# Recurrence: b of one direction and k of the other turned in alternation, in two portions around the cross products

## The chip, the cores and the metric

One core of a Trainium2 chip runs the whole layer in one launch. The metric is the device time in microseconds (us) of one execution; the kernel before was timed three times, and the median counts. A profile of one execution shows every instruction of the engines: TensorE (PE; its weight loads are listed as PEld), VectorE (DVE), ScalarE (ACT), GpSimd (POOL) and SyncE (SP, which issues transfers).

## The reference

One encoder layer over 2048 tokens of width 1024, in float32. What the change touches is the RWKV-7 recurrence of group A: 8 heads of 64, run over the tokens forwards and backwards.

```python
def rwkv7_step(S, inp):
    r, w, k, v, a, b = inp
    sa = jnp.einsum('dbhvk,dbhk->dbhv', S, a)
    S = S * w[..., None, :] + sa[..., None] * b[..., None, :] + v[..., :, None] * k[..., None, :]
    y = jnp.einsum('dbhvk,dbhk->dbhv', S, r)
    return S, y
...
    xs = (dirs(shared(heads(r))), dirs(heads(decay)), dirs(heads(kd)),
          dirs(shared(heads(v))), dirs(shared(-kk)), dirs(b))
    S0 = jnp.zeros((N_DIRS, B, H, N, N), jnp.float32)
    _, y = lax.scan(rwkv7_step, S0, xs)
```

Around it stand the input projection, banded attention, the output projection and a gated feed-forward part with a convolution; these are untouched.

## The kernel before, in words

The recurrence (`recurrence_block`, from L1076) doesn't step token by token. It cuts the 2048 tokens into 32 chunks of 64 and does each chunk with matmuls, both directions (d = 0, 1) side by side. A tile holds 8 heads as 4 units of 128 partitions, two heads to a unit, in partitions 0 to 63 and 64 to 127 (`HALVES`). So most matmuls are 64 x 64 and come in pairs, one for each half: rows 0 to 63 of the array into columns 0 to 63, and rows 64 to 127 into columns 64 to 127. These are two of the four 64 x 64 quadrants of the array, the diagonal ones.

The work is software-pipelined over slots (`for c in SLOTS`, L1414 on TensorE). In the slot of chunk c, TensorE goes through a fixed list of stages, each for direction 0 and then direction 1: x of chunk c (L1308), ak of chunk c+1, u, rb of c+1, the state products h (L1325, full 128 rows into 64 columns), y, then for chunk c+1 the turning of b (`tok_b_part`, L1360) and of k (`tok_part`, L1370), `cross` (L1394), for chunk c+8 `gram` (L1384), and for chunk c+1 `corner` (L1404).

Turning is a matmul with the identity: b and k of the chunk, which lie with channels on the partitions, are put into PSUM with tokens on the partitions. For each unit and half, b goes to the same half of the PSUM partitions (the diagonal quadrants), k to the other half (the off-diagonal ones). Both of a direction share a PSUM tile (`bank[d][3]`), and k of a direction waits for b of it (`tok_b`, L1371). ScalarE copies that tile to `rec_toks` (`tok_copy`, L1458, waiting for `tok`, L1459); the state products of the next slot read it.

`cross` and `corner` put together the solved 32-wide triangular blocks of a chunk: cross is copied from PSUM by ScalarE (`cross_copy`, L1490, to `rec_low`), and corner reads that copy; VectorE adds the corner to `rec_Z` (`merge`, L1619). Cross needs the blocks spread by ScalarE (`spread`, L1464, to `rec_Z` and `rec_side`) and the PSUM tile of the last y copied out (`y_copy`, L1476).

Nothing reorders this: each engine goes through its own written list, and waits on semaphores that the others count up. ScalarE's list of a slot (L1500) is x and u copies, spread, decay, y copies, `tok_copy`, growth (`growth`, L1452, for chunk c+9), cross copies, gram copies, each for both directions. Where chunk c+1 is a multiple of 4 ("fresh", L1502), its blocks have only just been solved, and spread stands behind the y copies instead of in front of decay. Growth ends with the slot that prepares chunk 23, gram with the one that prepares chunk 24.

Of the kernel before, what the change touches and what calls it, by code (L numbers as in the profile page):

```python
# [21 lines left out]
RU = RW // P  # L22
# [3 lines left out]
NCH = T // L  # L26
# [1049 lines left out]
def recurrence_block(nc, K):  # L1076
# [15 lines left out]
    LAG = 8  # L1092
    RING = LAG + 1
# [8 lines left out]
    with ExitStack() as ctx:  # L1102
        def sb(n, *s):
            return [ctx.enter_context(nc.sbuf_tensor(f"rec_{n}{d}", [P, *s], F32)) for d in range(2)]
# [4 lines left out]
        S = {}  # L1109
        for n in ("in_even", "in_odd", "v_even", "v_odd", "y_even", "y_odd", "raw_even", "raw_odd", "kept_even",  # L1110
                  "kept_odd",
                  "dec", "grow", "g_copied", "x_copied", "u_copied", "m_copied", "tok_copied", "v_copied", "y_copied",
                  "spread", "ar", "diag_a", "diag_b", "ak_masked", "rb_masked", "h_added", "h_decayed",
                  "merged", "b", "k", "gram", "cross", "corner", "x", "u", "h", "ak", "rb", "tok_b", "tok", "y", "v"):
            S[n] = [ctx.enter_context(nc.semaphore(f"rec_{n}{d}")) for d in range(2)]
        G = {n: ctx.enter_context(nc.semaphore("rec_" + n)) for n in
             ("init", "dec_set", "mask_in", "turned", "solved", "returned", "step", "eye_zero", "eye_set", "first_quarter_in")}
# [6 lines left out]
        bt = sb("b", RING, RU, L)  # L1124
        kt = sb("k", RING, RU, L)
# [3 lines left out]
        rb = sb("rb", 2, RU, L)  # L1129
# [19 lines left out]
        bank = [[ctx.enter_context(nc.psum_tensor(f"rec_bank{j}{d}", [P, RU, P], F32)) for j in range(4)]  # L1149
                for d in range(2)]  # L1150
# [12 lines left out]
        HALVES = [slice(0, 64), slice(64, 128)]  # L1163
        DIRS = range(2)

        def done(eng, name, d, n):

            if n > 0:
                eng.wait_ge(S[name][d], n)
# [33 lines left out]
        with nc.Block() as block:  # L1203
# [84 lines left out]
            def _(pe):  # L1288
                ident = K.const("ident")
# [67 lines left out]
                    each(bank[d][2][:, :, 0:L], bt[d][:, c % RING], ar[d][:, c % RING, :, L:]).then_inc(  # L1357
                        S["rb"][d], 1)

                def tok_b_part(c, d):  # L1360
                    done(pe, "v_copied", d, NCH // 2)
                    done(pe, "tok_copied", d, c)
                    to = bank[d][3].rearrange("p u (j t) -> p u j t", j=2)
                    for u in range(RU):
                        for h, rows in enumerate(HALVES):
                            mm = pe.matmul(to[rows, u, h], bt[d][rows, c % RING, u], ident[rows, rows], start=True,
                                           stop=True)
                    mm.then_inc(S["tok_b"][d], 1)

                def tok_part(c, d):  # L1370
                    done(pe, "tok_b", d, c + 1)  # L1371
                    to = bank[d][3].rearrange("p u (j t) -> p u j t", j=2)
                    for u in range(RU):
                        for h, rows in enumerate(HALVES):
                            mm = pe.matmul(to[HALVES[1 - h], u, h], kt[d][rows, c % RING, u], ident[rows, rows],
                                           start=True, stop=True)
                    mm.then_inc(S["tok"][d], 1)

                def v_part(r, d):
                    done(pe, "v_copied", d, r - 1)  # L1380
                    done(pe, parity("raw", r), d, 16 * (r // 2 + 1))
                    turned(bank[d][3 - r % 2 * 3][:, :, 0:L], raw_v(d, r)).then_inc(S["v"][d], 1)
# [31 lines left out]
                for c in SLOTS:  # L1414
                    now, ahead, front = live(c), live(c + 1), live(c + LAG)
                    for go, stage, n in ((now, x_part, c), (ahead, ak_part, c + 1), (now, u_part, c),
                                         (ahead, rb_part, c + 1), (now and c < NCH - 1, h_part, c),
                                         (now, y_part, c), (ahead, tok_b_part, c + 1), (ahead, tok_part, c + 1),
                                         (ahead, cross, c + 1), (front, gram, c + LAG),
                                         (ahead, corner, c + 1)):  # L1420
                        if go:
                            for d in DIRS:
                                stage(n, d)
                    for r in turns(c):
                        for d in DIRS:
                            v_part(r, d)

            @block.scalar
            def _(act):
# [26 lines left out]
                                         scale=KAPPA).then_inc(S["grow"][d], 1)  # L1456

                def tok_copy(c, d):  # L1458
                    done(act, "tok", d, c + 1)  # L1459
                    done(act, "h", d, c)  # L1460
                    copy(toks[d][:, :, :, :], bank[d][3].rearrange("p u (j t) -> p u j t", j=2)).then_inc(
                        S["tok_copied"][d], 1)
# [37 lines left out]
                for c in SLOTS:  # L1500
                    now, ahead, front, after = live(c), live(c + 1), live(c + LAG), live(c + LAG + 1)
# [1412 lines left out]
def phases(nc, K):  # L2914
# [42 lines left out]
    K.a_raw = right.enter_context(hold("up_a_raw", [P, 2, KD, P], F32, "right"))  # L2957
    hold_a(right, 1, "right")
    recurrence_block(nc, K)
    K.inv = [right.enter_context(hold(f"inv{n}", [P, NT], F32, "right")) for n in range(TN)]  # L2960
    K.early.close()
# [80 lines left out]
```

## Time and profile before

| | us |
|---|---|
| three timed runs | 3059.34, 3061.29, 3065.22 |
| median | 3061.29 |
| span of the profiled execution (first to last instruction) | 3048.9 |
| TensorE busy in it | 2789.9 (92%) |
| VectorE, ScalarE, GpSimd busy | 2058.0, 1363.4, 665.4 |
| recurrence, TensorE busy from 1100 to 1290 us | 183.35 of 190 |

The profiled execution's own time is its span and the 12 us or so that lie around every execution, start and end of the launch. Busy shares are of the whole span; the recurrence is about one sixth of it. An idle time in front of an instruction is put down to what ended last before it; "issue" means that the profile shows nothing that the engine waited for. A fp32 matmul of the program shows as two MATMUL records, each with its weight load. In a timeline, "x26" merges 26 records of one kind that follow one another, and its duration runs from the first start to the last end, so ends of one row overlap starts of the next.

### The profile page before, as it was taken

What the parts mean: (1) busy time and instruction counts of PE and PEld (TensorE: products, weight loads), DVE (VectorE), ACT (ScalarE), POOL (GpSimd) and SP (SyncE); (2) the same over time, 40 slices, a digit from 0 to 9 for tenths busy, and PEclk for the clock granted to TensorE, in tenths of its full rate; (3) what the DMA queues carried; (4) which work ended last, traced back from release to release, by engine and by line L of the source; (5) the groups of instructions that cost most, each with busy time, mean ns of one, the idle gap of its engine ahead of it and who ended that gap; (6) DMA issues with size and microseconds to landing.
All of it is one profiled execution on the core that took longest, in us unless ns stands there. A gap on an engine that the chain in (4) does not pass through costs nothing. (4 is left out here: it accounts for less than half of the span.)

```text
span 3048.9 us, 62296 instructions
## 1 busy us (share of the span) xinstructions
PE 2789.9 (92%) x24610; PEld 2226.5 (73%) x24610; DVE 2058.0 (68%) x3096; ACT 1363.4 (45%) x2618; POOL 665.4 (22%) x843
## 2 busy tenths in 40 slices
PE   7889989998659999996999789999799999799999
PEld 4655578884459999994667678888588888588887
DVE  6867623235586666634446878888888888587786
ACT  4547711116635555543244434455444454344443
POOL 5447700000037787721232000000000000000000
PEclk9999999999869999998999899999899999899999
DMA  4432222324794444334654132222122221726401
GB/s 131 149 94 50 49 80 68 77 55 162 286 285 148 139 144 143 95 110 160 193 176 152 68 116 77 83 83 80 56 83 80 83 77 66 278 98 225 158 28 56
DMA packets 302490, 361.25 MB, mean 118 GB/s; under 512 B 119977, under 2 KB 202409, under 8 KB 302082
## 3 DMA queue, kind: packets, MB, share of 16 engines
q1 hardware_dynamic: 297314, 352.01, 35.6%
q10 hardware_dynamic: 4896, 5.38, 0.5%
q8 instruction: 192, 3.15, 0.4%
q14 instruction: 88, 0.72, 0.1%
HBM read 254.16 MB, written 103.14 MB: 117 GB/s over the span
## 5 line engine op out<-in xcount | busy, mean ns | idle before, releaser
L99 PE MATMUL up_p<-up_b_hi,up_a_hi 128*128 128x512 f32 x1232 | 490.3, 398 | 43.2 <-ACT inv L2295 23.3
L100 PE MATMUL up_p<-up_b_lo,up_a_hi 128*128 128x512 f32 x1232 | 490.1, 398 | 0.0
L101 PE MATMUL up_p<-up_b_hi,up_a_lo 128*128 128x512 f32 x1232 | 489.6, 397 | 0.0
L99 PEld LDWEIGHTS up_p<-up_b_hi,up_a_hi 128*128 128x128 f32 x1232 | 233.7, 190 | 103.7 <-ACT inv L2295 24.6
L100 PEld LDWEIGHTS up_p<-up_b_lo,up_a_hi 128*128 128x128 f32 x1232 | 233.6, 190 | 56.0
L101 PEld LDWEIGHTS up_p<-up_b_hi,up_a_lo 128*128 128x128 f32 x1232 | 233.5, 189 | 55.4
L2738 ACT CAST down_a_hi<-down_a 128x512 fp32r<-128x512 f32 x154 | 96.0, 623 | 259.5 <-PE down_p_x L101 143.4
L2250 ACT CAST up_a_hi<-up_a_sum 128x512 fp32r<-128x512 f32 x132 | 81.4, 617 | 224.3 <-DVE up_a_sum L2409 147.3
L2753 DVE TENSOR_TENSOR down_a_lo<-down_a,down_a_hi 128x512 fp32r<-128x512 f32 x154 | 106.3, 690 | 97.5 <-ACT down_a_hi L2738 97.5
L2320 ACT ACTIVATE up_con<-up_raw,vecs_sb 128x1023 f32<-128x1023 f32 (+1 forms) x88 | 109.7, 1246 | 127.4 <-DVE up_raw L2479 83.9
L2485 DVE SCALAR_TENSOR_TENSOR up_con<-up_raw,vecs_sb,up_con 128x1023 f32<-128x1023 f32 (+1 forms) x88 | 113.1, 1285 | 65.9 <-ACT up_con L2320 65.9
L99 PE MATMUL down_p_x<-down_b_hi,down_a_hi 128*128 128x512 f32 x352 | 138.3, 393 | 19.8 <-DVE down_b_lo L2755 19.7
L776 ACT COPY rwkv_project_raw_pad<-p_rwkv 128x512 f32<-128x512 f32 x56 | 32.9, 588 | 255.0 <-PE p_rwkv L93 255.0
L815 DVE TENSOR_SCALAR rwkv_project_mix<-rwkv_project_raw_pad,rwkv_project_keep 128x2048 f32<-128x2048 f32 x13 | 16.7, 1287 | 191.3 <-ACT rwkv_project_raw_pad L776 191.3
L100 PE MATMUL down_p_x<-down_b_lo,down_a_hi 128*128 128x512 f32 x352 | 137.5, 391 | 0.0
L101 PE MATMUL down_p_x<-down_b_hi,down_a_lo 128*128 128x512 f32 x352 | 137.5, 391 | 0.0
L595 POOL TENSOR_SCALAR attention_prob<-attention_prob,attention_inv 128x384 f32<-128x384 f32 (+1 forms) x96 | 116.9, 1233 | 58.6 <-DVE attention_inv L662 58.6
L2417 DVE TENSOR_TENSOR up_a_lo<-up_a_raw,up_a_hi 128x512 fp32r<-128x512 f32 x174 | 119.1, 685 | 12.8 <-ACT up_a_hi L2250 12.8
L1200 POOL TENSOR_TENSOR rec_V<-rec_V,rec_part 128x31 f32<-128x31 f32 (+15 forms) x217 | 120.0, 553 | 17.0
L91 PE MATMUL mix_p_out<-mix_hi,mix_w_hi 128*128 128x512 f32 x256 | 110.4, 431 | 13.8 <-DVE mix_lo L1985 13.8
L1196 POOL TENSOR_TENSOR rec_part<-rec_W,rec_V 128x31 f32<-128x31 f32 (+15 forms) x217 | 117.4, 541 | 21.8 <-issue 5.6
L2417 DVE TENSOR_TENSOR up_a_lo<-up_a_sum,up_a_hi 128x512 fp32r<-128x512 f32 x132 | 91.4, 693 | 42.1 <-ACT up_a_hi L2250 32.9
(298 smaller groups left out, 7356.9 us busy)
## 6 DMA issues: line engine op xcount, KB each, us to landing
up_a_raw<-in_w_up SPq DMA_DIRECT2D x172, 256.0 KB, 2.7
rec_inp<-gate_chunks SPq DMA_DIRECT2D x64, 512.0 KB, 3.7
down_a<-in_w_down SPq DMA_DIRECT2D x88, 256.0 KB, 8.7
down_b<-act_out SPq DMA_DIRECT2D x88, 256.0 KB, 9.0
first_w<-in_w_attn SPq DMA_DIRECT2D x24, 512.0 KB, 3.5
rkv_chunks<-rwkv_project_mix SPq DMA_DIRECT2D x12, 1024.0 KB, 6.5
gate_chunks<-gates_out SPq DMA_DIRECT2D x3, 4096.0 KB, 12.2
act_out<-up_con SPq DMA_DIRECT2D x22, 512.5 KB, 2.6
```

What stands on the lines that cost most here:

```text
L91: pe.matmul(out, w_hi, x_hi, start=start, stop=False)
L99: pe.matmul(out, w_hi, x_hi, start=start, stop=False, skip_group_check=True)
L100: pe.matmul(out, w_hi, x_lo, start=False, stop=False, skip_group_check=True)
L101: return pe.matmul(out, w_lo, x_hi, start=False, stop=stop, skip_group_check=True)
L595: ops.tensor_scalar(prob[:, i % PB, lo:hi], prob[:, i % PB, lo:hi], inv[:, b % 2, h:h + 1], None, ALU.mult).then_inc(S[name], 1)
L1196: ops.tensor_tensor(product, W[:, below, b].unsqueeze(2).to_broadcast([P, n, b + 1]), V[:, b, cols].unsqueeze(1).to_broadcast([P, n, b + 1 ...
L1200: op = ops.tensor_tensor(V[:, below, cols], V[:, below, cols], product, ALU.add)
L2320: nc.scalar.activation(con[:, half, 0:count(g)], raw[:, half, cols(g)], ACT.Identity, scale=cw(1, half, g), bias=cb(half, g)).then_inc(S[f ...
L2417: tt(K.a_lo[i][:, :, :], of, f32(K.a_hi[i][:, :, :]), sub).then_inc(S[f"a_lo{i}"], 1)
L2485: stt(out=to, in0=raw[:, half, cols(g, -1)], scalar=cw(0, half, g), in1=to, op0=ALU.mult, op1=ALU.add).then_inc(S[f"tap1_{c}"], 1)
L2738: nc.scalar.copy(a_hi[:, s % 2], a_operand(i, k)).then_inc(S["a_hi"], 1)
L2753: tt(a_lo[:, s % 2], a_operand(i, k), a_hi[:, s % 2].bitcast(F32), sub).then_inc(S["a_lo"], 1)
```

## The change

`tok_b_part` and `tok_part` become one function, `tok_parts(c, b)`: it turns b of direction `b` and k of the other direction, unit by unit: two matmuls of b (both halves), two of k, and so on over the four units. It is called twice in a slot: with b = 0 ahead of the two cross products, with b = 1 behind them. The second call waits for the first to be through, since it writes the same PSUM tiles. Semaphore `tok` becomes `tok_k`; ScalarE's copy waits for `tok_b` and `tok_k` of its direction. ScalarE's order of work is not touched.

```diff
-                def tok_b_part(c, d):
-                    done(pe, "v_copied", d, NCH // 2)
-                    done(pe, "tok_copied", d, c)
-                    to = bank[d][3].rearrange("p u (j t) -> p u j t", j=2)
+                def tok_parts(c, b):
+
+                    k = 1 - b
+                    done(pe, "v_copied", b, NCH // 2)
+                    done(pe, "v_copied", k, NCH // 2)
+                    done(pe, "tok_copied", b, c)
+                    done(pe, "tok_copied", k, c)
+                    if b:
+                        done(pe, "tok_b", k, c + 1)
+                        done(pe, "tok_k", b, c + 1)
+                    to = [bank[d][3].rearrange("p u (j t) -> p u j t", j=2) for d in DIRS]
                     for u in range(RU):
                         for h, rows in enumerate(HALVES):
-                            mm = pe.matmul(to[rows, u, h], bt[d][rows, c % RING, u], ident[rows, rows], start=True,
-                                           stop=True)
-                    mm.then_inc(S["tok_b"][d], 1)
-
-                def tok_part(c, d):
-                    done(pe, "tok_b", d, c + 1)
-                    to = bank[d][3].rearrange("p u (j t) -> p u j t", j=2)
-                    for u in range(RU):
+                            mm_b = pe.matmul(to[b][rows, u, h], bt[b][rows, c % RING, u], ident[rows, rows],
+                                             start=True, stop=True)
+                        if u == RU - 1:
+                            mm_b.then_inc(S["tok_b"][b], 1)
                         for h, rows in enumerate(HALVES):
-                            mm = pe.matmul(to[HALVES[1 - h], u, h], kt[d][rows, c % RING, u], ident[rows, rows],
-                                           start=True, stop=True)
-                    mm.then_inc(S["tok"][d], 1)
+                            mm_k = pe.matmul(to[k][HALVES[1 - h], u, h], kt[k][rows, c % RING, u], ident[rows, rows],
+                                             start=True, stop=True)
+                        if u == RU - 1:
+                            mm_k.then_inc(S["tok_k"][k], 1)
...
-                                         (now, y_part, c), (ahead, tok_b_part, c + 1), (ahead, tok_part, c + 1),
-                                         (ahead, cross, c + 1), (front, gram, c + LAG),
-                                         (ahead, corner, c + 1)):
+                                         (now, y_part, c)):
+                        if go:
+                            for d in DIRS:
+                                stage(n, d)
+                    if ahead:
+                        tok_parts(c + 1, 0)
+                        for d in DIRS:
+                            cross(c + 1, d)
+                        tok_parts(c + 1, 1)
+                    for go, stage, n in ((front, gram, c + LAG), (ahead, corner, c + 1)):
                         if go:
                             for d in DIRS:
                                 stage(n, d)
...
                 def tok_copy(c, d):
-                    done(act, "tok", d, c + 1)
+                    done(act, "tok_b", d, c + 1)
+                    done(act, "tok_k", d, c + 1)
                     done(act, "h", d, c)
```

On TensorE, from the turning to the corner of one slot, in the kernel before (the last digit of a name is the direction; `rec_bank30` is the PSUM tile of direction 0 for b and k; side, Z and g are of cross, ar and b of gram, low of corner):

```order
L1366 MATMUL rec_bank30<-consts_sb,rec_b0 64x64 x8
L1366 MATMUL rec_bank31<-consts_sb,rec_b1 64x64 x8
L1375 MATMUL rec_bank30<-consts_sb,rec_k0 64x64 x8
L1375 MATMUL rec_bank31<-consts_sb,rec_k1 64x64 x8
L1294 MATMUL rec_bank10<-rec_side0,rec_g0 64x32 x8
L1294 MATMUL rec_bank11<-rec_Z1,rec_g1 64x32 x8
L1294 MATMUL rec_bank20<-rec_ar0,rec_b0 64x64 x8
L1294 MATMUL rec_bank21<-rec_b1,rec_ar1 64x64 x8
L1294 MATMUL rec_bank10<-rec_Z0,rec_low0 64x32 x8
```

The same place on TensorE in the changed kernel (each pair of turning rows stands four times, shown once):

```order
L1373 MATMUL rec_bank30<-consts_sb,rec_b0 64x64 x2
L1378 MATMUL rec_bank31<-consts_sb,rec_k1 64x64 x2
...
L1294 MATMUL rec_bank10<-rec_side0,rec_g0 64x32 x8
L1294 MATMUL rec_bank11<-rec_Z1,rec_g1 64x32 x8
L1373 MATMUL rec_bank31<-consts_sb,rec_b1 64x64 x2
L1378 MATMUL rec_bank30<-consts_sb,rec_k0 64x64 x2
...
L1294 MATMUL rec_bank20<-rec_ar0,rec_b0 64x64 x8
L1294 MATMUL rec_bank21<-rec_b1,rec_ar1 64x64 x8
L1294 MATMUL rec_bank10<-rec_Z0,rec_low0 64x32 x8
```

So k of direction 0 and b of direction 1 have moved behind the cross products; the count of matmuls is the same.

On ScalarE, in a fresh slot of the changed kernel, from the y copies to the gram copies (the order is that of the kernel before):

```order
L1491 COPY rec_ys0<-rec_bank10 128x256
L1491 COPY rec_ys1<-rec_bank11 128x256
L1483 ACTIVATE rec_Z0<-rec_upper,rec_masks 128x4x32 x2
L1485 ACTIVATE rec_side0<-rec_lower,rec_masks 128x4x32
L1483 ACTIVATE rec_Z1<-rec_lower,rec_masks 128x4x32 x2
L1485 ACTIVATE rec_side1<-rec_upper,rec_masks 128x4x32
L1473 COPY rec_toks0<-rec_bank30 128x512
L1473 COPY rec_toks1<-rec_bank31 128x512
L1466 ACTIVATE rec_grow0<-rec_inp 128x256
L1466 ACTIVATE rec_grow1<-rec_inp 128x256
L1505 COPY rec_low0<-rec_bank10 128x4x32
L1505 COPY rec_low1<-rec_bank11 128x4x32
```

Nothing moved here: the copies of the crosses still stand behind the token copies and growth. In other slots the four rows of `rec_Z` and `rec_side` stand further ahead.

## Rows read from the trace of the kernel before

**Rows 1.** the page's head, its busy line of TensorE, and the instruction queue

```profile
span 3048.9 us, 62296 instructions
...
PE 2789.9 (92%) x24610; PEld 2226.5 (73%) x24610; DVE 2058.0 (68%) x3096; ACT 1363.4 (45%) x2618; POOL 665.4 (22%) x843
...
q8 instruction: 192, 3.15, 0.4%
```

**Rows 2.** stretches: us, busy us (instructions) of each engine, granted clock, DMA

```profile
1100.00:1290.00 190.00, 183.35 (x5696) 178.65 (x5698) 123.96 (x263) 99.08 (x300) 149.06 (x257) 1.00 0.42 124
```

**Rows 3.** timeline of TensorE, slot of chunk 14: start us, us, operation, records

```profile
1125.57 0.93 PE L1366 MATMUL rec_bank<-consts_sb,rec_b 64*64 64x64 f32 x26
...
1126.38 0.22 PE L1375 MATMUL rec_bank<-consts_sb,rec_k 64*64 64x64 f32 x1
1126.39 0.22 PE L1366 MATMUL rec_bank<-consts_sb,rec_b 64*64 64x64 f32 x1
...
1128.11 0.68 PE L1294 MATMUL rec_bank<-rec_ar,rec_b 64*64 64x64 f32 x16
...
1129.06 0.64 PE L1294 MATMUL rec_bank<-rec_Z,rec_low 64*64 64x32 f32 x16
```

**Rows 4.** timeline of ScalarE, the same slot (in brackets: idle before it)

```profile
1125.78 0.37 ACT L1479 COPY rec_ys<-rec_bank 128x256 f32<-128x256 f32 x1 [1.02 <-PE rec_bank L1345]
1127.01 1.07 ACT L1461 COPY rec_toks<-rec_bank 128x512 f32<-128x512 f32 x2 [0.85 <-PE rec_bank L1375]
...
1128.59 0.43 ACT L1493 COPY rec_low<-rec_bank 128x128 f32<-128x128 f32 x2
```

**Rows 5.** timeline of ScalarE, slot of chunk 12 (fresh)

```profile
1098.10 1.04 ACT L1461 COPY rec_toks<-rec_bank 128x512 f32<-128x512 f32 x2
```

**Rows 6.** timeline of TensorE, the same fresh slot

```profile
1095.81 0.22 PE L1366 MATMUL rec_bank<-consts_sb,rec_b 64*64 64x64 f32 x1
...
1098.25 0.66 PE L1294 MATMUL rec_bank<-rec_Z,rec_g 64*64 64x32 f32 x16 [0.22 <-ACT rec_side L1473]
...
1099.97 0.65 PE L1294 MATMUL rec_bank<-rec_Z,rec_low 64*64 64x32 f32 x16
```

**Rows 7.** timeline of TensorE, slot of chunk 29 (no growth, no gram)

```profile
1351.10 0.92 PE L1366 MATMUL rec_bank<-consts_sb,rec_b 64*64 64x64 f32 x26
...
1353.84 0.66 PE L1294 MATMUL rec_bank<-rec_Z,rec_low 64*64 64x32 f32 x16
```

**Rows 8.** timeline of ScalarE, the same late slot

```profile
1352.54 1.07 ACT L1461 COPY rec_toks<-rec_bank 128x512 f32<-128x512 f32 x2 [0.85 <-PE rec_bank L1375]
```

**Rows 9.** timeline of TensorE before the turning of chunk 14: u, rb, h, y

```profile
1119.67 1.10 PE L1294 MATMUL rec_bank<-rec_xs,rec_Z 64*64 64x64 f32 x32
1120.61 1.10 PE L1294 MATMUL rec_bank<-rec_ar,rec_b 64*64 64x64 f32 x32
1121.64 1.15 PE L1331 MATMUL rec_bank<-rec_stacked,rec_toks 128*64 128x64 f32 x32
1122.72 0.33 PE L1294 MATMUL rec_bank<-rec_akrk,rec_vtok 64*64 64x64 f32 x4
```

**Rows 10.** waits in the recurrence, 915 to 1392: us in total, times, longest

```profile
ACT rec_toks L1461 <- PE rec_bank L1375: 26.2, 27, 3.9
...
PE rec_bank L1294 <- issue: 11.4, 20, 1.7
...
PEld rec_bank L1294 <- ACT rec_low L1493: 3.0, 11, 0.6
```

**Rows 11.** stretches around the drop of the clock, columns as in rows 2

```profile
990.80:994.20 3.40, 2.33 (x79) 2.24 (x77) 1.62 (x6) 1.48 (x7) 3.17 (x6) 1.00 0.32 97
1303.60:1307.00 3.40, 0.98 (x38) 0.98 (x40) 0.00 (x0) 0.26 (x1) 3.09 (x5) 1.00 1.09 351
1307.00:1317.20 10.20, 10.14 (x186) 10.11 (x180) 0.58 (x2) 2.35 (x6) 8.87 (x18) 0.50 0.39 110
```

**Rows 12.** line of the token copies: count, ns min/median/max

```profile
L1461 ACT COPY rec_toks<-rec_bank x64: 562/586/592, 915.0 to 1379.5; 128x512 f32<-128x512 f32 x64
```

More of the change, by code:

```diff
@@ L1113, in recurrence_block @@
                   "spread", "ar", "diag_a", "diag_b", "ak_masked", "rb_masked", "h_added", "h_decayed",
-                  "merged", "b", "k", "gram", "cross", "corner", "x", "u", "h", "ak", "rb", "tok_b", "tok", "y", "v"):
+                  "merged", "b", "k", "gram", "cross", "corner", "x", "u", "h", "ak", "rb", "tok_b", "tok_k", "y", "v"):
             S[n] = [ctx.enter_context(nc.semaphore(f"rec_{n}{d}")) for d in range(2)]
```

## The prediction

> **What bounds the kernel now.** I read the page first: TensorE is busy in 2789.9 of a span of 3048.9 us, but spread over stages with different limits [rows 1]. The three timed runs have a median of 3061.29 us, so 12.4 us lie around the profiled span, and I carry them along unchanged. The change touches only the recurrence, which runs to about 1392 us, so the windows came next: from 1100 to 1290 TensorE is busy 183.35 of 190 us at full clock, ScalarE only 99.08, VectorE 123.96 [rows 2]. TensorE works off its slots in order, so the question is whether something that TensorE needs comes late after the change. For that I read one slot on TensorE and the same slot on ScalarE.
>
> Take the slot that prepares chunk 14, and count from its first turning matmul, 1125.57 [rows 3]. Each program matmul is two records, so a portion of the change, 16 matmuls, is 32 records. After b, k and the two crosses the first gram starts at +2.54 and the corner products at +3.49. On ScalarE [rows 4] the copy of y of direction 1 starts at +0.21, the token copies at +1.44 (after 0.85 us in which ScalarE waited for k), the copies of the crosses (`rec_low`) at +3.02. The corner needs `rec_low`, and ScalarE takes its work strictly in the order written: token copies, growth, cross copies. So the corner hangs on the first token copy although it doesn't use it. In this slot that chain is done just as TensorE comes out of the grams (32 records at 29 ns from 1128.11: 1129.05, and the corner starts at 1129.06): little slack.
>
> How long that chain is when TensorE does wait for it is seen in a slot whose solved blocks are fresh (chunks 4, 8, ... 28). In chunk 12 the spreads stand in front of the token copies, which start, without a wait, at 1098.10 [rows 5]; the corner starts at 1099.97 [rows 6], later than cross and grams need (1098.25 + 0.46 + 0.94 = 1099.65), so TensorE did wait. So it is 1.87 us from the first token copy to the corner. In the last slots, which have no growth and no gram, it is 1352.54 to 1353.84 = 1.30 us [rows 7, 8]; there it sets the corner already, at +2.74, since nothing lies between cross and corner.
>
> **The change part by part.** The number of matmuls stays: 64 records of turning per slot. What moves is the order: b of direction 0 with k of direction 1, the crosses, then b of direction 1 with k of direction 0, then the grams. ScalarE's order stays.
>
> TensorE's side. One pair of 64-row quadrants gives 32 records in 0.94 us (1119.67 to 1120.61) [rows 9], 29 ns each. b uses the two diagonal quadrants, k the two others. Before, the two overlap only for a moment: at 1126.38 and 1126.39 k and b start beside one another [rows 3]. That the four work together at the pair's pace is thus shown for a few records only; for a portion of 32 records I bound it by 0.47 us (all four at full pace) and 0.94 us (no overlap). I take 0.5, near the lower end, because the rows show both kinds starting within 10 ns, and because the state products, two column halves that share all 128 rows, also pass 32 records in 1.08 us (1121.64 to 1122.72, drain included) [rows 9].
>
> Here a rule speaks against this. The Trainium skill (TensorE: Matmul & The Clock Gate, section "Part 3: Packing small matmuls — row/col tiling") says that a weight load runs beside matmuls in flight only where it goes to another row group; b and k of one unit share their rows. By that rule a portion would take about the 0.94 us. The state products, which share their rows too, don't show such a loss.
>
> Waits: the portions bring ten semaphores per slot instead of six. The second portion's waits for the first are long met, as two crosses lie between. Each portion's waits cost between nothing and the 0.14 us by which the y products start later than the state products' 0.94 us allow (1121.64 + 0.94 to 1122.72) [rows 9]; I have 0.03 in each 0.5.
>
> So the grams can start at 0.5 + 0.94 + 0.5 = +1.94 instead of +2.54, a gain of 0.6 us of TensorE's stream if nothing else decided.
>
> ScalarE's side. The token copy of direction 0 needs b (first portion) and k (now in the second). A copy starts 0.21 us after the first matmul of the stage that follows (y, above), so it starts at 1.94 + 0.21 = +2.15 instead of +1.44: 0.71 later. Queued behind it are the second token copy, growth and the cross copies; the crosses themselves are done half a microsecond earlier than those copies can begin. Then:
> - Ordinary slots with growth: corner at 2.15 + 1.87 = +4.02 instead of +3.49, 0.53 later. Chunks 1 to 23 have growth, five of them are fresh: 18 x 0.53 = 9.5 us.
> - Fresh slots with growth (4, 8, 12, 16, 20): the second cross waits for the spread until +2.44 (1098.25, with ScalarE's `rec_side` as releaser) [rows 6] and takes 16 x 29 ns = 0.46; before, the turning stood ahead of that wait and was hidden by it, now the second portion stands behind it in TensorE's order: 2.44 + 0.46 + 0.5 = +3.40, token copy at +3.61 instead of +2.29, 1.32 later. 5 x 1.32 = 6.6 us.
> - Ordinary last slots (25 to 27, 29 to 31): the corner moves with the token copy, 6 x 0.71 = 4.3 us.
> - Fresh last slots (24, 28): 2 x 1.32 = 2.6 us.
> - Chunk 0 is prepared before the loop proper, where the values come late anyway: nothing.
>
> Sum 23.0 us. After the corner comes the next x at once, and all later slots hang on it, so this goes to the end in full, but for what pauses swallow. TensorE has 11.4 us of idle time in 20 pauses with no releaser in the recurrence [rows 10]. The page has 192 packets on the instruction queue [rows 1], and two times 24610 instructions of TensorE in 192 packets are 256 each; I read the pauses as waiting for the next packet. A wait at the corner gives that packet time, so I let a third of the pauses go: -4 us. Net +19 us.
>
> A longer pause could also lower the clock. It did so once: TensorE was all but idle from 1303.6 to 1307.0, busy 0.98 us, and 10.2 us at 0.50 of the clock followed, which is 1.2 GHz; from 990.8 to 994.2, with pauses of 1.07 us in sum, it kept 1.00 [rows 11]. The new wait at the corner is about 1.2 us (from grams' end, near +2.87, to +4.02), so I expect no drop, and leave 5 us for one (half of its 10.2 us) in the range.
>
> Forecast: 3061.3 + 19 = 3080 us; own range 3070 to 3093 (portions of 0.47 to 0.6 us, pauses that swallow nothing or all of 11 us).
>
> **Rivals.**
> - *The quadrants don't overlap.* Each portion takes 0.94: grams at +2.82, token copy at +3.03, 1.59 later. Ordinary: corner at +4.90, 18 x 1.41 = 25.4; fresh 7 x 1.76 = 12.3; last 6 x 1.59 = 9.5; less 6 for pauses: +41, 3102 us. For: no row with more than a few records in all four. Against: those records, and the state products.
> - *k runs ahead.* In [rows 3] TensorE starts k while b records that stand ahead of it are outstanding. If it does so with k of direction 0 during the crosses, the first token copy starts before +1.67, and the second alone, which needs b of direction 1 on the crosses' own quadrants, decides, at +2.15. The chain from there is 0.48 shorter (1.07 us for both copies [rows 4], 0.59 for one [rows 12]): 1.39, or 0.82 without growth. Ordinary: corner at +3.54, 18 x 0.05 = 0.9; last 6 x 0.23 = 1.4; fresh 7 x 0.84 = 5.9; less 4: +4, 3065 us, no change that can be told. It decides from the point where k is 0.5 us ahead of its place. Against: the head start that the rows show is smaller, k at 1126.38 where b's 32 records would be through at 1125.57 + 0.94 = 1126.51.
> - *The pauses already cover it.* If the instruction packets rather than ScalarE set the slot, the later copies fall into pauses, and TensorE's 0.6 us less counts in the 18 ordinary slots: -10.8, with the fresh ones at nothing: 3050 us. Against: only 20 pauses in 31 slots, while ScalarE's chain is in every one.
>
> **How the numbers follow.** Forecast 0.63, no overlap 0.13, k ahead 0.16, pauses 0.08. Below 0.2% (6 us) a measurement of this kernel can't tell a change from none. Faster by more: the pauses, 0.07. Same: most of k ahead and the rim of the pauses' case, 0.12. Slower: 0.81. The range runs from 3063 (k ahead mostly left out below) to 3104 (no overlap inside).
>
> **What would show it.** In the profile after: records of b and k alternating at about 15 ns each; the token copies at about +2.15 in ordinary slots, and ScalarE's wait for k in front of them grown from 26.2 us in 27 waits [rows 10] to over 40; a new wait of TensorE for `rec_low` of over 10 us in total against 3.0 now [rows 10]; fresh slots lengthened most. Wrong it would be if the corner starts where the grams end, or if a portion takes 0.9 us.

## The result

The changed kernel takes 3084.01 us (median of 4 runs, 3081.90 to 3086.97), the kernel before 3062.35 us (the three runs above and one more): by the medians 21.7 us slower. The ratio of the two is put at 1.0064, 95% interval 1.0052 to 1.0077, which is somewhat less, 19.6 us (16 to 24). The forecast was 3080 us, 19 more than its own base.

First a correction to the text ahead. The profiled execution of the changed kernel took 3082.77 us with a span of 3081.0, so only 1.8 us lie around a span, not 12. The profiled execution of the kernel before was simply a quick one, quicker than every timed run (its span of 3048.9 makes some 3051 us; its 23 runs in the first set of experiments lie between 3054.9 and 3071.3). Differences between single profiles below therefore say where time went, and only medians say how much.

The page of the changed kernel (beside [rows 1]):

```profile
span 3081.0 us, 62394 instructions
...
PE 2775.0 (90%) x24610; PEld 2207.6 (72%) x24610; DVE 2062.1 (67%) x3096; ACT 1358.3 (44%) x2618; POOL 662.8 (22%) x843
```

As many matmuls as before, and TensorE is even busy 14.9 us less. Its waits in the recurrence, from 915 to 1425 (beside [rows 10]: us in total, times, longest):

```profile
ACT rec_toks L1473 <- PE rec_bank L1378: 50.3, 25, 3.5
PEld rec_bank L1294 <- ACT rec_low L1505: 33.0, 26, 1.6
PE rec_bank L1294 <- ACT rec_low L1505: 29.4, 26, 1.4
...
PE rec_bank L1294 <- ACT rec_side L1485: 14.9, 15, 7.5
PE rec_bank L1294 <- issue: 12.5, 14, 1.4
...
PE rec_bank L1345 <- issue: 4.3, 4, 1.7
```

ScalarE's wait for k has grown from 26.2 to 50.3 us, and TensorE's matmuls now wait 29.4 us in 26 slots for `rec_low`, the copies of the cross products, where they waited 0.5 us before (the weight loads' wait for it went from 3.0 to 33.0 us). Of the 14.9 us for `rec_side`, 7.5 are one wait, in front of the first cross of all; the other 14 waits stand in the seven fresh slots. Busy less and waiting more in sum: TensorE lost its lead to ScalarE.

The slot of chunk 14 on TensorE (beside [rows 3]), with the alternation at its start and the wait at its end:

```profile
1138.90 0.27 PE L1378 MATMUL rec_bank<-consts_sb,rec_k 64*64 64x64 f32 x2
1138.95 0.22 PE L1345 MATMUL rec_bank<-rec_rb,rec_stacked 64*64 64x64 f32 x2
1139.01 0.22 PE L1373 MATMUL rec_bank<-consts_sb,rec_b 64*64 64x64 f32 x1
1139.01 0.22 PE L1378 MATMUL rec_bank<-consts_sb,rec_k 64*64 64x64 f32 x1
1139.02 0.22 PE L1373 MATMUL rec_bank<-consts_sb,rec_b 64*64 64x64 f32 x1
1139.02 0.22 PE L1378 MATMUL rec_bank<-consts_sb,rec_k 64*64 64x64 f32 x1
...
1139.42 0.23 PE L1373 MATMUL rec_bank<-consts_sb,rec_b 64*64 64x64 f32 x2
1139.47 0.61 PE L1294 MATMUL rec_bank<-rec_side,rec_g 64*64 64x32 f32 x16
...
1140.47 0.54 PE L1373 MATMUL rec_bank<-consts_sb,rec_b 64*64 64x64 f32 x5
1140.74 0.27 PE L1378 MATMUL rec_bank<-consts_sb,rec_k 64*64 64x64 f32 x2
...
1141.13 0.57 PE L1294 MATMUL rec_bank<-rec_ar,rec_b 64*64 64x64 f32 x14
...
1143.34 0.66 PE L1294 MATMUL rec_bank<-rec_Z,rec_low 64*64 64x32 f32 x16 [1.11 <-ACT rec_low L1505]
```

Two records of b and two of k start within 0.02 us. The first portion lasts from 1138.90 to the cross at 1139.47, 0.57 us, the first 0.1 of it beside the last products of y; from 1139.01 on it is 30 records in 0.44 us (the row before the cross, 1139.42, is the last), 14.5 ns each. In the second portion no record starts for some 0.2 us (to 1140.74). The grams begin near 1141.1, +2.2 from the first turning record, and behind them TensorE stands idle for 1.11 us: the corner comes at +4.44, before at +3.49. The same slot on ScalarE (beside [rows 4]):

```profile
1139.22 0.37 ACT L1491 COPY rec_ys<-rec_bank 128x256 f32<-128x256 f32 x1 [1.03 <-PE rec_bank L1345]
1141.44 1.07 ACT L1473 COPY rec_toks<-rec_bank 128x512 f32<-128x512 f32 x2 [1.84 <-PE rec_bank L1378]
1142.40 0.73 ACT L1466 ACTIVATE rec_grow<-rec_inp 128x256 f32<-128x256 f32 x2
1143.02 0.43 ACT L1505 COPY rec_low<-rec_bank 128x128 f32<-128x128 f32 x2
```

After the copy of y it now waits 1.84 us for k; before, 0.85. From the first token copy to the corner it is 1143.34 - 1141.44 = 1.90 us, with nothing idle between.

The fresh slot of chunk 12 on TensorE (beside [rows 6]), and on ScalarE the copy of y and the token copies (beside [rows 5]):

```profile
1109.29 0.65 PE L1294 MATMUL rec_bank<-rec_side,rec_g 64*64 64x32 f32 x16 [0.88 <-ACT rec_side L1485]
1110.16 0.60 PE L1294 MATMUL rec_bank<-rec_Z,rec_g 64*64 64x32 f32 x14 [0.22 <-ACT rec_side L1485]
1110.57 0.27 PE L1378 MATMUL rec_bank<-consts_sb,rec_k 64*64 64x64 f32 x2
...
1113.36 0.66 PE L1294 MATMUL rec_bank<-rec_Z,rec_low 64*64 64x32 f32 x16 [0.62 <-ACT rec_low L1505]
```

```profile
1107.98 0.37 ACT L1491 COPY rec_ys<-rec_bank 128x256 f32<-128x256 f32 x1 [1.61 <-PE rec_bank L1345]
...
1111.46 1.07 ACT L1473 COPY rec_toks<-rec_bank 128x512 f32<-128x512 f32 x2 [1.35 <-issue]
```

Here the crosses, earlier by one portion, run into the wait for the spread (0.88 and 0.22 us), and the second portion stands behind it: token copy at +3.79 from the first turning record (1107.67), corner at +5.69; before, +4.16.

A late slot, chunk 29 (beside [rows 7, 8]), whose first turning record is at 1378.10:

```profile
1381.68 0.66 PE L1294 MATMUL rec_bank<-rec_Z,rec_low 64*64 64x32 f32 x16 [1.45 <-ACT rec_low L1505]
```

```profile
1378.41 0.37 ACT L1491 COPY rec_ys<-rec_bank 128x256 f32<-128x256 f32 x1 [1.03 <-PE rec_bank L1345]
1380.38 1.07 ACT L1473 COPY rec_toks<-rec_bank 128x512 f32<-128x512 f32 x2 [1.60 <-PE rec_bank L1378]
```

Corner at +3.58 (before +2.74), 1.30 us behind the token copy as before, and TensorE idle for 1.45 us.

The first cross and the first corner of all, those of chunk 0, in the kernel before and in the changed one:

```profile
914.26 1.06 PE L1294 MATMUL rec_bank<-rec_side,rec_g 64*64 64x32 f32 x16 [4.79 <-ACT rec_side L1473]
...
917.75 1.01 PE L1294 MATMUL rec_bank<-rec_Z,rec_low 64*64 64x32 f32 x16
```

```profile
919.46 1.06 PE L1294 MATMUL rec_bank<-rec_side,rec_g 64*64 64x32 f32 x16 [7.48 <-ACT rec_side L1485]
...
924.38 0.66 PE L1294 MATMUL rec_bank<-rec_Z,rec_low 64*64 64x32 f32 x16 [0.75 <-ACT rec_low L1505]
```

Here too the second portion stands behind a wait for the spread: the corner comes 4.9 us behind the cross instead of 3.5.

### The profile page after: what moved, and what is told of

It is laid out like the page before. It is cut to its first block and busy times, and to the rows that moved or that the text cites. A ratio compares the mean times of both kernels' runs of the same rounds, so it can differ in the third digit from the quotient of the medians.

```text
span 3081.0 us, 62394 instructions
## 1 busy us (share of the span) xinstructions
PE 2775.0 (90%) x24610; PEld 2207.6 (72%) x24610; DVE 2062.1 (67%) x3096; ACT 1358.3 (44%) x2618; POOL 662.8 (22%) x843
## 3 DMA queue, kind: packets, MB, share of 16 engines
q10 hardware_dynamic: 4896, 5.38, 0.5%
## 5 line engine op out<-in xcount | busy, mean ns | idle before, releaser
L815 DVE TENSOR_SCALAR rwkv_project_mix<-rwkv_project_raw_pad,rwkv_project_keep 128x2048 f32<-128x2048 f32 x13 | 16.7, 1287 | 190.1 <-ACT rwkv_project_raw_pad L776 190.1
## 6 DMA issues: line engine op xcount, KB each, us to landing
gate_chunks<-gates_out SPq DMA_DIRECT2D x3, 4096.0 KB, 12.2
```

## The experiments

The theory to test: ScalarE's order, with token copies and growth ahead of the cross copies, holds the corner. Its rival: TensorE's own side, that is its waits, its pauses and the split into portions. "Pauses" below are the rows of TensorE's matmuls with "issue" as releaser, added up over the recurrence; "waits" of the last column are wait instructions of TensorE in the compiled program. Pauses and waits are of one profile each. The runs were made in four sets, each with runs of the kernel before (medians 3062.35, 3065.10, 3065.28 and 3063.47 us), so a difference between medians of two sets is uncertain by some 3 us; where that matters, the difference of the ratios stands beside it.

| kernel | median us | ratio to before, 95% | pauses us | matmuls' wait for rec_low us | waits |
|---|---|---|---|---|---|
| before | 3062.4 to 3065.3 | 1 | 15.6 | 0.5 | 1534 |
| after (the change) | 3084.01 | 1.0052 to 1.0077 | 21.1 | 29.4 | 1630 |
| act_cross_first | 3071.61 | 1.0014 to 1.0036 | 42.0 | 0 | 1630 |
| before_cross_first | 3064.51 | 0.9989 to 1.0013 | 23.1 | 0 | 1534 |
| both_ahead_of_cross | 3076.60 | 1.0035 to 1.0072 | 29.8 | 3.9 | 1630 |
| not_alternated | 3090.37 | 1.0074 to 1.0106 | 16.5 | 31.8 | 1630 |
| k_mostly_left_out | 3065.75 | 0.9989 to 1.0013 | 21.1 | 0 | 1630 |
| after_late_wait_inline | 3086.44 | 1.0042 to 1.0083 | 22.9 | 27.6 | 1630 |
| before_fewer_waits | 3053.09 | 0.9935 to 0.9969 | 17.8 | 0.5 | 1220 |
| cross_first_fewer_waits | 3061.55 | 0.9975 to 0.9996 | 29.7 | 0 | 1253 |
| before_more_waits | 3082.11 | 1.0042 to 1.0072 | 35.1 | 0.5 | 1850 |
| after_fewer_waits | 3075.97 | 1.0029 to 1.0064 | 16.7 | 31.9 | 1253 |
| ahead_cross_first_fewer | 3059.27 | 0.9976 to 0.9999 | 22.2 | 0 | 1253 |

**Cross copies first on ScalarE**, in the changed kernel (act_cross_first) and in the kernel before (before_cross_first):

```diff
-(ahead and fresh, spread, c + 1), (ahead, tok_copy, c + 1),
-(after, growth, c + LAG + 1), (ahead, cross_copy, c + 1),
+(ahead and fresh, spread, c + 1), (ahead, cross_copy, c + 1),
+(ahead, tok_copy, c + 1), (after, growth, c + LAG + 1),
```

> The changed kernel with one edit on ScalarE: in a slot the cross copies stand ahead of the token copies and growth. Theory (the loss is ScalarE's order: token copies wait for the second portion and hold back the cross copies that the corner needs): the corner comes right behind the grams; ordinary slots 0.6 us shorter than in the kernel before, last slots 0.8, fresh slots about equal, -15 us in sum, of which pauses for instructions take a third or more back: 3050 to 3056, faster than the kernel before. Rival (the loss is on TensorE itself: ten semaphores instead of six, the second portion waiting for the first): nothing changes, 3080 to 3087.

> The kernel before with the same edit on ScalarE alone. Theory: in ordinary slots TensorE comes out of the grams just when the cross copies are done, so nothing is won there; fresh slots 0.3 us and last slots 0.2 us shorter, -3 us in sum: 3056 to 3062. If the order on ScalarE were worth as much without the change on TensorE, it would be 3050 or less.

In the kernel before, the order makes no difference; in the changed one it is worth 12.4 us (3084.01 to 3071.61; 12 by the ratios). So the wait at the corner is ScalarE's order, and it hardly exists before the change (0.5 us). But 12.4 is less than the 21.7 lost and far less than expected. The waits of act_cross_first, 915 to 1425, show what came in its place:

```profile
PE rec_bank L1294 <- issue: 27.3, 32, 2.3
PE rec_bank L1294 <- ACT rec_side L1485: 14.6, 15, 7.5
PE rec_bank L1345 <- issue: 7.3, 7, 2.1
```

No row for `rec_low` is left, but the pauses without a releaser have doubled, 21.1 to 42.0 us. I read them as having lain inside the wait at the corner; what these two profiles show is the exchange itself, 29.4 us of the one for 20.9 us of the other.

**The portions put back, and the alternation undone.** both_ahead_of_cross turns both portions before the crosses; not_alternated keeps the portions around the crosses, but each first turns all of b and then all of k.

```diff
                     if ahead:
                         tok_parts(c + 1, 0)
+                        tok_parts(c + 1, 1)
                         for d in DIRS:
                             cross(c + 1, d)
-                        tok_parts(c + 1, 1)
```

```diff
-                        if u == RU - 1:
-                            mm_b.then_inc(S["tok_b"][b], 1)
+                    mm_b.then_inc(S["tok_b"][b], 1)
+                    for u in range(RU):
...
```

> The changed kernel with both portions ahead of the two crosses (quadrants still alternated, ScalarE as in both kernels). Theory: the position behind the crosses is what costs; the token copies start near +1.6 again, corner as in the kernel before in all kinds of slots: 3058 to 3067, the loss is gone. Rival (TensorE's waits): the second portion now waits openly for the first, 0.3 us more per slot than in the changed kernel: 3085 to 3095.

> The changed kernel, but inside a portion all of b and then all of k (same two portions around the crosses, same waits). Theory: a portion takes about 0.74 us instead of 0.46 (k overlaps the end of b by some 0.18), the second portion ends 0.56 us later and the token copies and the corner with it: 31 x 0.56 = 17 us on top of the changed kernel, a third back from pauses: 3092 to 3101. If the four quadrants side by side were worth nothing: 3084 as the changed kernel.

The alternation itself gains: without it the split kernel is 6.4 us slower still (8 by the ratios), somewhat less than expected. The portions around the crosses cost 7.4 us (3084.01 against 3076.60), but only 3 by the ratios, whose intervals overlap, so the times alone don't settle this; the matmuls' wait for `rec_low` falls from 29.4 to 3.9 us. And yet the kernel with the alternation alone stays 11.5 us behind the kernel before (16 by the ratio), where I had expected no more than some 2. Its waits say where part of that is:

```profile
PE rec_bank L1294 <- issue: 20.9, 27, 2.9
PE rec_bank L1373 <- PE rec_bank L1378: 8.1, 31, 0.3
...
PE rec_bank L1294 <- ACT rec_low L1505: 3.9, 11, 0.5
```

With no crosses between them, the second portion waits 0.26 us for the first in every one of 31 slots, 8.1 us, which the crosses between the portions had hidden. So little of the alternation is left: from the copy of y to the first cross it is 1.17 us (median of the slots that are not fresh), in the kernel before 1.28.

**k left out for three of four units** of act_cross_first, to see whether instruction supply sets the pauses.

```diff
-                        for h, rows in enumerate(HALVES):
+                        for h, rows in enumerate(HALVES if u == RU - 1 else ()):
                             mm_k = pe.matmul(to[k][HALVES[1 - h], u, h], ...)
```

> The alternated kernel with the cross products' copies first on ScalarE, and k turned for the last of the four units alone: k's other 24 matmuls in a half slot's list of instructions are left out of each portion (48 fewer TensorE instructions a slot, of some 907), so the output isn't the reference's; everything that waits for k waits at the same place as before. Rival (TensorE's diagonal chain of waits and the copies behind it set the slot, and the pauses only fill time that would be waited anyway): the time stays at 3068 to 3075 us, as the copies still come at the same semaphores; at most the matmuls' own 0.35 us a slot goes if TensorE is busy without a wait there.

Neither expectation holds: 5.9 us less (7 by the ratios), not 24 and not nothing. The pauses did fall by half:

```profile
PE rec_bank L1294 <- issue: 15.7, 23, 2.1
PE rec_bank L1373 <- issue: 2.8, 4, 1.5
```

and the recurrence of the profiled execution (first to last of the state products) fell from 465.8 to 450.3 us. Some of it was given back elsewhere: in these two profiles the stretches ahead of the recurrence and behind it, which the edit doesn't touch, are 3.3 and 7.4 us longer. The mean granted clock of its ten runs is 0.9590, that of act_cross_first's twelve 0.9606; at two levels of 1 and 0.5 that is about 2 x 0.0016 x 3070 = 10 us more at the lower one, worth 5 us (an estimate). So the number of instructions bears on the pauses, but the time doesn't follow it in proportion.

That the pauses have to do with instruction packets rests on three counts. In act_cross_first the pauses between 1121 and 1176 stand 255, 513, 256, 256, 255, 257, 255, 513 and 512 TensorE instructions apart, all near multiples of 256. And leaving out 2 x 768 instructions of matmul took the page's packets from 192 to 186:

```profile
q8 instruction: 186, 3.05, 0.4%
```

Last, the packets themselves are in the trace. Between the first corner and the last, each of the 51 pauses of act_cross_first ends 1.1 to 1.7 us after a packet of the instruction queue (q8) has landed, though packets come only every 4.2 us (median); so does each of the 25 in the kernel before and of the 25 in the changed one. So a pause is the wait for the next 256 instructions.

**The other order of two waits on ScalarE** (after_late_wait_inline).

```diff
-                    done(act, "tok_b", d, c + 1)
-                    done(act, "tok_k", d, c + 1)
+                    for name in ("tok_k", "tok_b") if d == 0 else ("tok_b", "tok_k"):
+                        done(act, name, d, c + 1)
```

> The changed kernel with ScalarE's two waits ahead of the token copy in the other order for the direction whose k comes last, so that the wait that ends last is in the copy itself and not in an instruction of its own ahead of it. After the change that copy began 0.42 us behind the last turning of k, before it 0.26. Theory (ScalarE's order holds the corner, so each 0.1 us on the token copy is one on the corner): 31 slots x 0.1 to 0.16 us = 3 to 5 us less than the changed kernel, 3079 to 3081 us. Rival (the 0.42 us come from the copy's other waits, or the corner is held elsewhere): no difference, 3083 to 3086 us.

No difference (ratio 1.0063, the changed kernel's 1.0064): the idea that a tenth of a microsecond before the token copy lies in the order of its waits falls.

**Waits left out and added.** A list remembers what each engine has waited for already, and drops repeats, on all engines (the first diff; in the kernel before, the changed one, act_cross_first, and last in a kernel with both portions ahead of the crosses and the cross copies first); before_more_waits repeats waits long met ahead of b (the second).

```diff
-            if n > 0:
+            if n > waited.get((id(eng), name, d), 0):
+                waited[id(eng), name, d] = n
                 eng.wait_ge(S[name][d], n)
```

```diff
                     done(pe, "tok_copied", d, c)
+                    for _ in range(5):
+                        done(pe, "v_copied", d, NCH // 2)
+                        done(pe, "tok_copied", d, c)
```

> The kernel before, with every wait left out that the same engine has already made for the same count or a higher one: some 140 wait instructions fewer on TensorE over the program, most of them in the recurrence. Theory of instruction supply and of waits as instructions of their own: 140 x 16 ns = 2 us less if they only count as instructions, up to 140 x 50 ns = 7 us less if each holds TensorE's sequencer where nothing hides it: 3055 to 3063 us, 2 to 7 us below the kernel before. Rival (what is queued behind such a wait is in TensorE's queue already): no difference.

> The alternated kernel with the cross products' copies first on ScalarE, with the same waits left out (some 80 fewer on TensorE). Theory of instruction supply: the pauses, 41.6 us there, fall by 1 to 4 us, and the time to 3066 to 3071 us. Rival: no difference, 3071 to 3074 us.

(The counts of 140 and 80 in these two were of groups in a listing. In the compiled programs it is 314 and 377 instructions.)

> The kernel before with ten more waits that have long been met ahead of each direction's turning of b: in the compiled program 316 more wait instructions on TensorE (1850 instead of 1534), as many more as before_fewer_waits had fewer (1220), and nothing else changed. Theory (a met wait that is an instruction of its own costs TensorE's queue 27 to 39 ns: -12.2 us for 314 fewer there, -10.1 us for 377 fewer in the alternated kernel): 8 to 13 us slower than the kernel before, 3073 to 3078 us; the change's 96 more waits then cost 2.6 to 3.7 us of its 19 to 22. Rival (those waits were dear for where they stood, and met waits in a row cost next to nothing): within 3 us of the kernel before.

> The changed kernel with every wait left out that the same engine has already made: 1253 wait instructions on TensorE instead of 1630. Theory (waits cost TensorE some 30 ns each wherever it is the one that is late; the corner is still held by ScalarE's low copy, so what TensorE saves between the turning and the corner is lost, and what it saves ahead of the turning counts): 6 to 11 us less than the changed kernel, 3073 to 3078 us. Rival (the corner's wait swallows nothing, all 377 count as in the alternated kernel with the cross copies first, or more): 3070 us or less. Rival (the corner swallows all): 3082 to 3086 us.

> Alternation alone: both alternated portions ahead of the cross products, as the turning stood before the change; ScalarE copies the cross products first (no difference for the kernel before); repeated waits left out as in before_fewer_waits. So it differs from before_fewer_waits (3053.1 us) in the alternation, in the second portion's wait for the first, and in ScalarE's order. Theory (turning with four quadrants at once takes some 0.3 us a slot off TensorE, given back as the second portion's wait for the first, 7.8 us in 30 slots with both portions ahead, and as pauses in the supply of instructions): 3056 to 3064 us, slower than before_fewer_waits. Rival (with ScalarE's order and the waits mended, the alternation is worth its busy time): 3043 to 3050 us.

Waits that are met cost time. 314 fewer take 12.2 us off the kernel before (15 by the ratio), 39 ns each; 377 fewer take 10.1 us off act_cross_first (12 by the ratios), 27 ns; 316 more, all in front of b, add 18.6 us, 59 ns each and more than expected. The first two prices put the whole gain down to TensorE, which isn't shown: the same edit drops 334 waits of ScalarE and VectorE as well (648 instructions in all in the kernel before, 711 in the changed one). The 316 are TensorE's alone. In the profile of before_more_waits the pauses without a releaser grow from 15.6 to 35.1 us; in front of b (L1369) there are 14 where the kernel before had two, though most of the added time stands at other lines:

```profile
PE rec_bank L1294 <- issue: 21.5, 31, 2.1
PE rec_bank L1331 <- issue: 5.6, 8, 1.7
PE rec_bank L1369 <- issue: 5.1, 14, 2.0
```

The 14 in front of b are the only pauses of this profile, between the first corner and the last, that do not follow a packet within 1.1 to 1.7 us. The added wait instructions start 0.106 us one behind the other, five in a row for each direction, so a slot has 1.1 us of them; from the copy of y to the first cross it is 1.73 us instead of 1.28 (medians of the slots that are not fresh), and 31 x 0.45 = 14 us would be most of the 18.6.

before_fewer_waits and cross_first_fewer_waits came out 2 and 4 us below the best I had expected. In the changed kernel the same 377 are worth 8.0 us (5.5 by the ratios, whose intervals overlap), within what the theory gave, and TensorE's wait for ScalarE grows a little, as it would if TensorE got there sooner:

```profile
PE rec_bank L1297 <- ACT rec_low L1508: 31.9, 29, 1.7
```

That fits a corner held by ScalarE. With repeated waits gone everywhere, the alternation alone (ahead_cross_first_fewer, 3059.27) is still 6.2 us behind before_fewer_waits (3053.09; 11 by the ratios); in its trace the second portion's wait for the first is 6.2 us:

```profile
PE rec_bank L1376 <- PE rec_bank L1381: 6.2, 29, 0.3
```

before_fewer_waits beats both kernels: 0.9952 of the kernel before, without the change.

## Why the prediction was right, and where it was not

**The mechanism.** Right, and shown by act_cross_first against before_cross_first: the first token copy needs k of the second portion, ScalarE keeps its order, and the corner waits. The signs that the prediction named are there, k and b at 14.5 ns a record, the wait for k at 50.3, the wait for `rec_low` at 29.4, the fresh slots lengthened most, but for one: the token copies came later than +2.15 in ordinary slots (+2.54 in chunk 14).

**The overlap of the quadrants.** I took 0.5 us a portion; the first takes 0.57 to the cross, 0.1 of it beside the y products (from the first record to the last a portion takes 0.52 us in the median). By the rule of the Trainium skill (TensorE: Matmul & The Clock Gate, section "Part 3: Packing small matmuls — row/col tiling"), a weight load runs beside matmuls in flight only on another row group, which would have made it about 0.94, as estimated in the prediction. This trace doesn't agree: b and k share their rows and go at twice the pair's pace. The rival of 3102 us is out.

**The slots.** Measured from the copy of y (the first turning record itself starts some 0.1 us earlier against it than before, as k overtakes the last y products), the late slot's corner moved from 2.74 - 0.21 = 2.53 to 1381.68 - 1378.41 = 3.27, 0.74 where 0.71 stood in the sum. The fresh slot's moved to 1113.36 - 1107.98 = 5.38 from 1099.97 - 1096.07 = 3.90, 1.48 where 1.32 stood; its copy of y in the kernel before:

```profile
1096.07 0.37 ACT L1479 COPY rec_ys<-rec_bank 128x256 f32<-128x256 f32 x1 [2.60 <-PE rec_bank L1345]
```

The ordinary one's: 1143.34 - 1139.22 = 4.12 against 3.28, 0.84, of which some 0.2 is the pause in the second portion; chunk 21, without a long pause, has 0.66. I had 0.53. The chain from token copy to corner was right (1.87 and 1.30 forecast, 1.90 and 1.30 measured); the token copy itself was too early in the sum, by 0.03 us in the late slot, 0.08 in the fresh one and more in ordinary ones. Over all slots of the two profiles, pauses included, the stretch from the copy of y to the corner grew by 13.2 us in the 18 ordinary slots, 6.2 in the five fresh ones, 2.6 in the six late ones (five of them by 0.74 each; the sixth was held up in the kernel before by the idle stretch of [rows 11]) and 2.6 in the two late fresh ones: 24.7 us, where 23.0 stood. From the first corner to the last the recurrence grew by as much, from 462.5 to 486.8 us, so the loss lies in that stretch. Chunk 0, which I put at nothing, adds 1.4 us: a term that was missing.

**The pauses.** Here a step failed. I let a third of 11.4 us be swallowed, as if the pauses were a stock that a wait could only take from. They are not fewer after the change: 15.6 us over all lines in the kernel before's profile, 23.1 in that of before_cross_first, a more usual execution, and 21.1 in the changed kernel's. They hang on where each 256 instructions end, so they move when the program moves. That taking the wait at the corner away brings out 42 us of them I had not seen coming: my expectations for act_cross_first and both_ahead_of_cross missed by 15 and 10 us.

**The waits as instructions.** Another. I put ten semaphores instead of six at 0.03 us a portion, 1.9 us in all. The compiled program has 96 more wait instructions; at the 27 to 59 ns from above that would be 2.6 to 5.7 us, partly in the shadow of the corner's wait.

**The clock.** I expected no drop from waits of 1.2 us and left 5 us for one. From 1100 us to the last corner it fell four times in the profile of the changed kernel (17.1 us at the lower level), once in that of the kernel before (10.2 us). Stretches of the changed kernel around two falls (columns as in [rows 2]):

```profile
1329.20:1332.60 3.40, 1.95 (x91) 1.82 (x89) 0.00 (x0) 0.37 (x1) 2.96 (x5) 1.00 0.69 177
1332.60:1339.40 6.80, 5.42 (x103) 5.23 (x105) 0.58 (x2) 1.78 (x5) 5.85 (x13) 0.50 0.14 46
1363.40:1366.80 3.40, 1.78 (x70) 1.65 (x70) 0.00 (x0) 1.53 (x5) 0.00 (x0) 0.99 0.42 121
1366.80:1370.20 3.40, 3.40 (x70) 3.40 (x68) 0.58 (x2) 0.37 (x1) 0.00 (x0) 0.50 0.02 5
```

TensorE had been idle for 1.45 and 1.62 us of the 3.40 us ahead, in the late slots where the corner waits longest, and then ran at 0.50, 1.2 GHz. Over the runs the mean granted clock is 0.9607 for the changed kernel (4 runs) and 0.9625 for the kernel before (23): 2 x 0.0018 x 3080 = 11 us more at the lower level, worth some 5 us. That is a rough estimate: the four runs lie between 0.959 and 0.963.

**The sum.** So the net was near partly by luck: the slots with chunk 0 gave some 3 us more than forecast, the clock perhaps 5 that I had left out of the sum, and the 4 us that I took off for pauses aren't borne out. Together that would be more than the 20 to 22 us measured. The two profiles exaggerate, since that of the kernel before was a quick execution with few pauses; from before_cross_first, of a more usual time, to the changed kernel the stretch from first corner to last grew by 17.2 us (469.6 to 486.8). The rivals "k runs ahead" (3065) and "the pauses already cover it" (3050) are out as forecasts: k does start among the last y records, but only by 0.1 us; and the corner waits for `rec_low` in 26 slots, so the pauses didn't cover it.

**What stays open.** Why the time doesn't follow the pauses: leaving out instructions halved them and shortened the recurrence by 15.5 us in one profile, yet took only some 6 us off the time. What makes up the 6.5 us by which act_cross_first stays behind the kernel before: pauses, waits and the fresh slots are named, but not separated. And why a met wait costs 27 ns in one place and 59 in another; how much of the 39 and 27 is TensorE's at all no run here shows.

## What to carry to other kernels

Before an operation is split to save one engine time, follow the other engine's written order: a consumer that stands ahead of an unrelated, more urgent copy drags that copy along by as much as its own input moves. A wait that hides pauses is not all gain when it is removed, so price an edit's removal by a run and not by the wait's own row. And count waits as instructions: dropping those that their engine has already made was worth more here (12 us) than the alternation, which brought nothing by itself.

## What the hardware did that I had not expected

Four 64 x 64 quadrants took turns at 14.5 ns a record for 30 records in a row, with pairs of them sharing their rows. Pauses of up to 2.3 us on TensorE (act_cross_first) fell at whole multiples of 256 instructions, within a few, and each ended 1.1 to 1.7 us after a packet of instructions had landed. A wait that had long been met and stood as an instruction of its own in front of b cost 59 ns of the kernel's time, though ten of them in front of b might have been thought to hide behind the queue of matmuls.
